# Two thirds of the projection unit rv0 move ahead of the first low-rank products

### What does this kernel compute?

```python
h = _rms(x, P['norm_mix_pre'])
proj = jnp.einsum('btd,dc->btc', h, P['w_in'])
hq, hf, hi, hg, rw, sq, sk, sv, gq, gk, gv, ga, gg = _split(proj, IN_WIDTHS)
...
def _rwkv7(p, shift0, s0, mu, w0, w2, a0, a2, g2, k_k, k_a, r_k, ln_w, ln_b):
    prev = jnp.concatenate([shift0.astype(F32)[:, None], p[:, :-1]], axis=1)
    xs = p + (prev - p) * mu.astype(F32)
    r, k, v, w_in, a_in, g_in = _split(xs, (GROUP_WIDTH, GROUP_WIDTH, GROUP_WIDTH, RW_DECAY_RANK, RW_A_RANK, RW_GATE_RANK))
    w = -jax.nn.softplus(-(w0.astype(F32) + jnp.tanh(w_in) @ w2.astype(F32))) - 0.5
    decay = jnp.exp(-jnp.exp(w))
    a = jax.nn.sigmoid(a0.astype(F32) + a_in @ a2.astype(F32))
    ...
```

### What does the change do?

Of the three jobs of rv0, those of the first two thirds of the tokens now stand ahead of the low-rank products and the first scan; the last third stays behind the scan. No job is added or left out, and what each computes is the same. The ring's banks follow the order of the jobs, so the low-rank products and two thirds of rv0 use other banks than before.

```diff
     jobs.append(("T", "rk1", 2))
     jobs.append(("shift", "rk1"))
+    jobs.extend((("T", "rv0", 0), ("T", "rv0", 1)))
     jobs.extend(("lw", 0, g) for g in range(3))
     jobs.append(("scan", 0))
-    all_tokens("rv0")
+    jobs.append(("T", "rv0", 2))
     jobs.append(("rs_cols",))
     jobs.append(("shift", "rv0"))
     jobs.append(("sq", 0))
```

### What did one profiled run look like?

The page is one execution under the profiler, slowest core; times in us unless marked ns, Lnnn a source line. Parts: engine busy times, 40 slices in busy tenths (PEclk is TensorE's granted clock), DMA queues, the critical chain, the costliest instruction groups (busy, mean ns, idle before and its releaser), DMA issues.

```text
span 659.2 us, 11370 instructions; the slowest of 8 cores (651.3 to 659.2 us)
## 1 busy us (share of the span) xinstructions
PE 603.2 (92%) x4844; PEld 553.8 (84%) x4844; DVE 275.2 (42%) x590; ACT 186.6 (28%) x421; POOL 62.7 (10%) x93
## 2 busy tenths in 40 slices
PE   0996999999999989979999898999999889999995
PEld 0794998899998978978778886886878789999995
DVE  2858424565015145338735614755742541110003
ACT  1742010753335243431112233135344111110001
POOL 1006112000000110034310000001100000000000
PEclk9997899999999999998969877899999989999998
DMA  8505214134302020223000001030003799999600
GB/s 242 176 29 156 95 52 139 57 118 169 98 0 65 1 65 1 88 60 111 1 1 1 33 2 65 1 129 1 1 3 117 220 317 293 308 334 328 239 2 35
DMA packets 23570, 68.46 MB, mean 104 GB/s; under 512 B 3672, under 2 KB 5216, under 8 KB 21600
## 3 DMA queue, kind: packets, MB, share of 16 engines
q1 hardware_dynamic: 22944, 64.98, 30.1%
q0 software_dynamic: 288, 2.10, 1.1%
q10 hardware_dynamic: 288, 0.66, 0.4%
HBM read 66.10 MB, written 1.63 MB: 103 GB/s over the span
## 4 chain that ended last, share of the span: by engine, by line
PE 80%; DVE 10%; ACT 3%; DMA 3%; issue 2%; SPq 0%; POOL 0%; DVEq 0%; ACTq 0%
PE ps L2267 9%; PE ps L2253 8%; PE ps L621 8%; PE ps L623 7%; PE ps L622 7%; PE ps L1304 5%; PE ps L703 5%; PE ps L1330 4%; DMA buffer<-in_x 3%; PE ps L2042 2%; PE ps L1272 2%; PE ps L2242 1%; PE ps L732 1%; PE ps L1561 1%; PE ps L1804 1%
## 5 line engine op out<-in xcount | busy, mean ns | idle before, releaser
L621 PE MATMUL ps<-h_hi,w_in_split 128*128 128x344 f32 (+1 forms) x168 | 58.1, 346 | 17.8 <-DVE h_lo L540 17.3
L621 PE MATMUL ps<-w_in_split,h_hi 128*128 128x256 f32 (+1 forms) x224 | 68.0, 303 | 1.1 <-DVE w_in_split L616 1.1
L623 PE MATMUL ps<-w_in_split,h_lo 128*128 128x256 f32 (+1 forms) x224 | 66.0, 295 | 0.0
L622 PE MATMUL ps<-w_in_split,h_hi 128*128 128x256 f32 (+1 forms) x224 | 66.0, 295 | 0.0
L2267 PE MATMUL ps<-buffer 128*128 128x136 f32 x512 | 59.5, 279 | 0.0
L2267 PEld LDWEIGHTS ps<-buffer 128*128 128x128 f32 x512 | 59.4, 190 | 0.0
L622 PE MATMUL ps<-h_lo,w_in_split 128*128 128x344 f32 (+1 forms) x168 | 56.4, 336 | 0.0
L623 PE MATMUL ps<-h_hi,w_in_split 128*128 128x344 f32 (+1 forms) x168 | 56.1, 334 | 0.0
L2253 PE MATMUL ps<-buffer 128*128 128x136 f32 x448 | 52.3, 279 | 1.3 <-DVE buffer L2348 1.3
L2253 PEld LDWEIGHTS ps<-buffer 128*128 128x128 f32 x448 | 52.0, 190 | 1.5 <-DVE buffer L2348 1.5
L621 PEld LDWEIGHTS ps<-h_hi,w_in_split 128*128 128x128 f32 (+1 forms) x168 | 32.8, 195 | 21.2 <-issue 17.3
(11 more groups left out here) (297 smaller groups left out, 986.0 us busy)
## 6 DMA issues: line engine op xcount, KB each, us to landing
buffer<-in_w_up SPq DMA_DIRECT2D x8, 2048.0 KB, 28.7
buffer<-in_w_down SPq DMA_DIRECT2D x8, 2048.0 KB, 28.8
buffer<-in_w_in SPq DMA_DIRECT2D x9, 1024.0 KB, 6.8
buffer<-in_w_in SPq DMA_DIRECT2D x17, 512.0 KB, 6.8
buffer<-in_x SPq DMA_DIRECT2D x3, 1376.0 KB, 17.0
buffer<-in_w_out SPq DMA_DIRECT2D x4, 1024.0 KB, 5.2
buffer<-in_const_c SPq DMA_DIRECT2D x1, 1408.0 KB, 8.9
buffer<-in_x SPq DMA_DIRECT2D x1, 544.0 KB, 6.9
```

The source lines that it names most:

```text
L621: pe.matmul(out, a_hi, b_hi, start=first, stop=False)
L622: pe.matmul(out, a_hi, b_lo, start=False, stop=False)
L623: return pe.matmul(out, a_lo, b_hi, start=False, stop=last)
```

### How long did it take before?

| | before |
|---|---|
| time, median of 3 runs | 660.9 us (659.8 to 660.97) |
| the profiled execution, its own time | 661.29 us |
| its span on the slowest core | 659.2 us |
| spans of the 8 cores | 651.3 to 659.2 us |
| TensorE busy | 603.2 us (92%) |
| VectorE busy | 275.2 us (42%) |
| ScalarE busy | 186.6 us (28%) |
| GpSimd busy | 62.7 us (10%) |
| share of PE in the chain that ended last | 80% |
| bytes moved | 68.46 MB |

### What was predicted before the run?

TensorE was taken to set the time around the change: 6.5 us of pause and 4.5 of clock put it 11.0 ahead, less 0.5 taken off, so 660.9 - 10.5 = 650.4 us, range 648.2 to 654.0.

### What happened to the run time?

Change in run time: -1.4%.

| | before | after |
|---|---|---|
| time, median | 660.45 us (659.8 to 660.97, 4 runs) | 651.4 us (651.18 to 651.58, 4 runs) |
| ratio | | 0.9863, 95% interval 0.9846 to 0.988 |
| the profiled execution, its own time | 661.29 us | 651.58 us |
| its span on the slowest core | 659.2 us (core 2) | 649.6 us (core 4) |
| mean of the 8 spans, worked out | 656.65 us | 647.26 us |

The kernel became 9.05 us (1.4%) faster. Forecast were 10.5 us from the 660.9 us known then, which is 10.05 us against this median of before. In the later runs the cores of one die or the other were often slowed by some per cent, whatever the kernel, so only times and cores without this are compared, or the stretch of a core ahead of where it began, and of the last experiment there is no time.

A forecast was written before the change was run, and what follows sets the result against it.

The forecast's parts named there:

- TensorE sets the time there and pauses once: Around the change nearly all chain waits are TensorE's products; it idles once, 6.46 us, after rk1 until ScalarE's tanh is through.
- The 48 passes of two thirds of rv0 start at once: In the pause: weights split at 55.20, so passes start at 55.68, take 7.6 us and end at 63.3, after tanh.
- The last third of rv0 finds its PSUM bank emptied just in time: Third group of rv0 reuses the bank of rk1's last group, emptied at 65.27; low-rank products end at 65.2.
- TensorE is 11.0 us ahead at the end of rv0: Products of L694, behind rv0, start at 69.1 and not 80.1 us: 6.5 of pause and 4.5 of clock.
- The clock gives 4.5 us: Behind the pause, low-rank products and first rv0 products no longer run at granted clock 0.50, saving 4.5 us.
- 0.5 us off for new waits and for the slow stretch behind the thin products: Behind L694: 0.5 us deducted for the slow stretch and for waits that the earlier TensorE may meet.
- No new waits on VectorE's chain: Two evictions, about 1 us, precede the first scan harmlessly; otherwise two new pauses give about 672 us; chance of slower 0.02.

The follow-up runs named there:

- the last experiment: The changed kernel with the nine one-column products behind rv0 spread over the eight depth slices of rv1's first third; no time, mean span of cores 0 to 3 647.2 us.

### Why was the prediction right?

The main cause is that TensorE no longer stands still for ScalarE's tanh, whose output the low-rank products read, and so keeps its clock. Before, it idled for 6.46 us on every core ahead of the first low-rank products, and then ran at the lower of its two levels (granted clock 0.50 from 60 to 70 us on the slowest core); after the change there is no such wait and the clock is 1.00 there. In the mean of the eight cores TensorE is 9.4 us ahead when the next weight unit, rv1, is done, and nothing of that is lost afterwards. About 6.3 us of it are useful products put into the pause and 3.9 are clock, less 0.8 given back. The 3.9 are shown by themselves: with the old job order and 39 products that nobody reads in the pause, the stretch from the first low-rank product to the end of rv0 shrank from 17.3 us in the mean to 13.4, and the kernel took 3.2 us less (ratio 0.9952) without any useful work having moved. The 6.3 are the difference: the stretch shrank on from 13.4 to 5.9 us (7.5), and the low-rank products themselves start 1.2 us later (63.0 in the mean of the cores, 61.8 before).

Step by step:

- TensorE sets the time there and pauses once: right. With one third of rv0 ahead instead of two, the pause was 2.4 us and the kernel took 655.9 us (one run), between the 660.45 before and the 651.4 after.
- The 48 passes of two thirds of rv0 start at once when the unit ahead of it is done, since their split weights are ready, and take 7.6 us: right. Their first weight load shows 0.34 us of idle time, and no wait for weights stands ahead of them.
- The last third of rv0 finds its PSUM bank emptied just in time: right within 0.5 us; its weight load waits 0.48 us, its products lose no more than 0.2.
- TensorE is 11.0 us ahead at the end of rv0: measured 11.0 on the core it was worked out from (80.1 and 69.1), and 10.15 in the mean of the cores. That it fits to a tenth on the one core is in part luck: the input came 0.3 us earlier there in the execution after (the last products for the norm of x start at 47.4 us and not 47.7), which made up for small losses that were not in the sum.
- The clock gives 4.5 us: mis-sized for the chip. The core that it was worked out from had the dearest clock of all eight. It needed 18.0 us from the first low-rank product to the end of rv0, the mean core 17.3 and the cheapest 16.5, so the clock cost 4.6, 3.9 and 3.1 us.
- 0.5 us off for new waits and for the slow stretch behind the thin products (nine products of a single column, 18 passes, that serve the norm and stand in a row behind rv0): too small for the stretch. It is worth 1.5 us where it occurs (15.0 us for the thin products and rv1 and not 13.4). Two of eight cores had it before, six after, so the mean core gives back 0.8 us. The core that the forecast was worked out from had it before and not after. With the thin products spread among the dense ones of rv1 the stretch was gone on all six cores that can be compared, at a cost of 2 us for the broken rhythm, more than it gave.
- No new waits on VectorE's chain: right. The two evictions that now precede the first scan cost nothing that is seen later; even with all three thirds ahead, the scan later still, the next 195.5 us of TensorE's work kept their length, and the mean of the cores' spans was no longer than with two thirds (646.6 and 646.0 us against 644.5 to 647.7), though the slowest core took 652.0 and 652.9 us.

So the direction and the mechanism held, and the sizes came out too high. In the mean of the cores the forecast of 10.5 us is 1.1 above the 9.4 measured: 0.6 because one core's clock was taken for that of all, 0.3 in what comes back behind the thin products, 0.2 in the pause. The time of the kernel, that of the slowest core, fell by 9.05 us. It is not the same core before and after: the slowest before gained 11.4 us and the slowest after 8.0.

The Trainium skill, page "TensorE: Matmul & The Clock Gate", section "HAM oscillation — how this bites in real kernels", says that a wait between blocks of work lets the clock gate throttle TensorE again, so that the next block starts at the lower rate. This case agrees: 0.50 behind the pause, 1.00 when it is filled. Its section "What's actually happening" says that this gate passes either half or all of the clock and nothing between. The passes here bear that out, starting 0.16 or 0.28 us apart; a mean of 0.83 in a window of 10 us is a mix of the two.

### What carries over to other kernels?

When TensorE waits for another engine, price the wait twice: its length, and what the next products lose at the lower clock, read from a later row of the same line at the full clock. Work that is independent and whose weights and banks are ready belongs into such a gap, and it should cover all of it: here two thirds of rv0 gave back the pause of 6.46 us and all 3.9 us of clock, while one third, 3.8 us of work, gave back 4.1 us of pause and only 1.4 of clock. Take the clock's price from all cores and not from the slowest one alone, since stretches at the lower level differ from core to core, and expect that some of it may come back behind a row of thin products, as it did here.

### What did the runs show of the hardware that was not expected?

- With a pause of 2.4 us the clock still fell on all eight cores (11.2 or 12.8 us where 9.7 would do), and it cost 1.5 or 3.1 us. On the three cheaper cores it fell only behind the six low-rank passes that followed the pause, which took 1.98 us there; with no pause ahead of them the same passes were followed by no fall.
- A busy TensorE can drop to the lower level too: behind 2 us of passes of a single column, reported as busy, the clock fell on six of eight cores after the change and on two before. With these passes spread among dense ones it fell on none of six. Why it falls on some cores and not on others stays open.
- One such column product costs 0.22 us in a row of nine (2.0 us for all) but 0.5 us between dense passes of 344 columns (0.98 us and not 0.47 for a slice), with 0.21 us of idle time at its weight load.
- Products that nobody reads can save time by keeping the clock: 6.2 us of them in a pause of 6.46 us made the kernel 3.2 us faster.
